# A hybrid decoder step on eight cores: each engine's order of pieces written out as a sequence of kinds

## The diff under test

The tables `PLACE`, `SHIFT` and `LATER` and the functions that made them (some 440 lines) are gone. In their place stands one text for each engine that names the kinds in their order, `ts*3` for three in a row; the indices within a kind count up, as before. In the new sequences VectorE's work on SBUF is placed apart from GpSimd's. The programs of the engines, which do the work of each piece, are the same.

```diff
-        def front(st):
...
-        PLACE = {p: k / 64 - 2 for k, (p, _) in enumerate(front(0))}
...
-        SHIFT = {
-            ("amat", 0): -0.133,
...
-        LATER = {
-            "PE": {
-                ("amat", 0): 0.078,
...
+        RANGES = {
+            "fin gf plt s_bh s_gn s_kk s_lora s_norm s_out s_pmix s_pool s_sig s_tr s_yT s_z xs": ((0, 1),),
+            "wl": ((0, 2),),
+            "dns rs ups": ((0, 4),),
+            "s_tok": ((0, 5),),
+            "band lora mixp s_st1 s_st2 wo": ((0, 8),),
+            "wi": ((0, 9),),
+            "amat gbn gfin gsq gvar norm out tr u w0 xl": ((0, 16),),
+            "h2 y": ((0, 17),),
+            "cum kk m pre sa sig x": ((0, 32),),
+            "ts": ((0, 112),),
+            "dn": ((0, 4), (0, 16),),
+            "neu": ((0, 16), (0, 6),),
+            "cd cu": ((1, 4), (0, 8),),
+            "lw": ((1, 4), (0, 16),),
+            "up": ((0, 4), (0, 4), (0, 8),),
+        OWN = {kind: [(kind,) + i for i in itertools.product(*(range(*r) for r in ranges))] for kinds, ranges in RANGES.items() for kind in kinds.split()}
...
+        OWN = {kind: [(kind,) + i for i in itertools.product(*(range(*r) for r in ranges))] for kinds, ranges in RANGES.items() for kind in kinds.split()}
+
+        RUN = {
...
+            "DVE": """
+                wi norm*2 wi wl ts*2 wi lora wi ts wl ts cum ts*3 wi cum ts neu pre wi ts pre wi*2 cum ts*3 wi cum ts*2 wo s_norm pre*2 norm tr wo amat norm neu wo ts lora s_tr ts neu s_z s_pool neu
+                ts neu cum ts*3 neu tr s_bh ts pre cum amat ts*2 m wo ts wo ts neu pre neu s_kk cum neu ts s_st1 ts*2 m neu norm cum gbn wo neu gvar norm pre neu pre neu amat ts wo*2 tr ts m neu gfin
...
+            "POOL": """
+                kk pre kk pre kk pre kk pre amat kk pre amat kk m pre s_st1 kk pre kk m pre amat m kk m pre kk amat s_st1 pre m kk pre kk m pre amat m s_st1 kk m pre kk pre amat kk m s_st1 pre m kk
+                pre amat m s_st1 m kk pre amat kk pre m s_st1 kk m pre kk pre amat s_st1 m*2 kk pre amat kk pre m*2 kk pre kk pre s_st1 amat m kk m pre kk pre kk amat m pre kk m pre amat m kk m pre kk
+                amat pre m kk m pre kk pre amat m amat m*5
+            """,
...
-        def in_order(late):
-
-            seq = sorted(PLACE, key=lambda p: PLACE[p] + SHIFT.get(shifted(p), 0.0) + late.get(shifted(p), 0.0))
-            own = {kind: iter(sorted(p for p in PLACE if p[0] == kind)) for kind in {p[0] for p in PLACE}}
-            return [next(own[p[0]]) for p in seq]
-
-        ORDERS = {engine: in_order(late) for engine, late in LATER.items()}
+        def in_order(run):
+            own = {kind: iter(pieces) for kind, pieces in OWN.items()}
+            kinds = [(word.split("*") + ["1"])[:2] for word in run.split()]
+            return [next(own[kind]) for kind, n in kinds for _ in range(int(n))]
+
+        ORDERS = {engine: in_order(run) for engine, run in RUN.items()}
```

More of the change, by code:

```diff
@@ L1 @@
+import itertools
 import numpy as np
@@ L460, in build_program @@
-        SAMPLE = {-1: [("s_norm", 0)] + [("s_tok", k) for k in range(5)] + [("s_tr", 0), ("s_z", 0), ("s_lora", 0), ("s_pool", 0), ("s_pmix", 0)], 0: [("s_bh", 0), ("s_sig", 0), ("s_kk", 0)],
-                  **{s + 1: [("s_st1", s), ("s_st2", s)] for s in range(8)}, 10: [("s_gn", 0)], 11: [("s_yT", 0)], 12: [("s_out", 0)]}
-        WOUTS = {-1: [("wo", c) for c in range(3)], 0: [("wo", c) for c in range(3, 8)]}
-        PLACE = {p: k / 64 - 2 for k, (p, _) in enumerate(front(0))}
[L467 to L471, removed]
@@ L473, in build_program @@
         TSEQ = [0, 1, 2, 3, NTILE] + list(range(4, NTILE))
         HSEQ = {t: n for n, t in enumerate(TSEQ)}
[L476 to L559, removed]
@@ new lines, in build_program @@
+        OWN = {kind: [(kind,) + i for i in itertools.product(*(range(*r) for r in ranges))] for kinds, ranges in RANGES.items() for kind in kinds.split()}
+        RUN = {
+            "SP": """
+                norm*2 s_tok wo norm wo*2 s_kk u s_tok*4 norm u*3 s_tr s_pool wo*3 norm wo s_st2 wo norm*2 out u s_st2 norm u s_st2 u out norm s_st2 out s_st2 out u norm out u norm*2 s_st2 norm u out
+                u s_st2 norm u out u out norm out u s_st2 norm u out s_gn out plt w0 u out xl w0 xl w0 xl w0 xl w0 xl w0 xl w0*2 out w0 xl w0 xl w0 xl w0 out w0 xl w0 out w0 out xl*3 lw*2 fin w0 xl*2
+                lw xl lw*22 gf lw*23 y*17
+            """,
+            "PE": """
+                norm*2 ts*2 sig ts*5 sig ts kk ts sig kk sig ts*3 kk ts*2 u*2 s_norm kk s_tok*3 tr norm s_tok amat norm band neu s_tok x neu ts*2 neu s_tr u*2 neu s_pool sig ts sig neu s_lora ts sig
+                ts*2 neu kk tr ts sa sig ts*3 amat m ts kk neu x mixp neu ts neu ts sa kk m ts neu band neu norm gvar gbn u norm x mixp neu kk u ts*2 amat sa neu m tr band neu gfin x neu ts sa gbn ts
+                neu sig m sig out kk neu sig x ts*2 neu ts sig amat kk ts neu tr mixp gvar ts*3 neu sa kk ts m gfin neu x ts sa neu gbn m neu out kk ts norm*2 neu gvar u x amat ts sa neu ts u gfin tr
+                ts*2 m neu sig x neu gbn sig ts sa neu sig m neu sig out kk ts gvar x neu band ts*2 sa amat kk ts*4 neu m neu ts x neu mixp gfin neu sa gbn kk m gvar neu out ts neu norm kk norm tr u
+                ts*2 x amat u ts neu tr sa ts s_pmix m neu sig gbn band x sig gfin sig*2 sa neu m kk neu out neu ts*2 neu ts gvar ts*2 amat kk ts neu x tr sa gbn ts m ts neu x ts neu mixp sa kk gfin
+                neu m out neu norm ts x gvar norm neu kk ts sa u ts u amat ts neu ts tr m gbn band neu x sig gfin sig sa neu m sig*2 out gvar ts*2 neu kk neu x amat ts*2 neu ts neu kk tr sa ts gbn ts
+                neu m gfin x ts neu sa ts kk mixp m kk ts neu out norm gvar norm neu x ts neu ts u sa amat m neu u ts tr band neu x gbn sa sig gfin ts m neu sig*3 neu x kk neu out ts gvar ts neu ts*3
+                sa amat kk ts*2 tr m ts neu mixp x neu gfin ts sa kk neu ts m neu norm kk out gvar neu norm u neu x amat sa u ts tr gbn ts neu m ts x band neu sig gbn sa ts sig s_yT neu sig*2 gfin m
+                neu kk out ts*2 neu x gvar ts neu ts*3 amat kk ts sa neu ts*2 m gbn neu ts x tr sa plt gfin kk m neu out neu kk neu*2 gvar x mixp sa amat gfin neu m neu s_out x gbn h2 sa neu m neu out
+                neu*2 tr amat x h2 gvar gbn tr sa h2 m h2 neu x neu sa gfin up out h2 neu m neu up neu up gvar neu x up h2 sa ups up m gbn h2 x sa h2 m gfin gvar up out gfin up*2 h2 fin out up*2 h2*2
+                dn*2 h2*2 dn*2 up*2 h2 up*2 h2 up*2 h2 dn*3 up*6 dn h2 up*3 dn up dn*2 up*2 dn up*6 dn*2 up*2 dn*2 up*2 ups up*2 dn up dn up dn up dn up*5 dn up dn*2 up dn up dns up*5 dn up dn up dn
+                up dn up*5 dn up*2 dn up dn*2 up*5 dn*2 ups up*4 dn*2 up*4 dn*2 dns up*2 dn*2 up*6 dn*3 ups up*2 dn up*8 dn*3 up*2 dn up*2 dns up*2 dn up*2 dn*3 up*6 dns dn up*2 xs dn up*2 dn*2 up*6
+                dn up dn*3 up*5 dn*4
+            """,
+            "DVE": """
+                wi norm*2 wi wl ts*2 wi lora wi ts wl ts cum ts*3 wi cum ts neu pre wi ts pre wi*2 cum ts*3 wi cum ts*2 wo s_norm pre*2 norm tr wo amat norm neu wo ts lora s_tr ts neu s_z s_pool neu
+                ts neu cum ts*3 neu tr s_bh ts pre cum amat ts*2 m wo ts wo ts neu pre neu s_kk cum neu ts s_st1 ts*2 m neu norm cum gbn wo neu gvar norm pre neu pre neu amat ts wo*2 tr ts m neu gfin
+                neu ts gbn lora ts s_st2 neu cum m out neu pre neu ts cum ts*2 amat ts pre s_st1 tr gvar ts neu ts cum ts neu s_st2 m ts neu gfin neu ts gbn cum pre out m neu ts norm neu pre norm amat
+                gvar ts neu lora s_st1 ts gfin tr ts m neu ts cum neu gbn neu m ts s_st2 out cum neu ts neu pre neu ts amat ts*2 cum pre gvar m ts neu ts*3 neu gfin m neu gbn pre cum s_st1 neu out ts
+                neu norm tr neu norm pre ts amat ts s_st2 gvar lora tr ts m ts neu s_pmix gbn s_st1 gfin cum neu s_st2 neu m out neu cum ts neu ts*2 pre gvar ts amat s_st1 ts*2 tr neu gbn pre m ts neu
+                cum ts*2 neu gfin neu pre m out neu norm cum ts norm neu s_st2 ts pre neu ts amat lora ts gvar s_st1 ts tr m gbn neu gfin cum s_st2 out m neu*2 ts*2 neu amat cum ts neu gvar ts pre ts
+                tr neu gbn ts pre m ts neu gfin cum ts*2 neu cum pre*2 m ts out norm neu norm neu*3 s_st1 gvar ts amat m ts lora tr ts neu gbn gfin ts neu m neu cum rs neu s_st2 out ts pre neu ts*2
+                cum ts amat ts gvar pre neu ts tr ts m cum ts neu gfin neu ts cum ts neu norm pre out pre neu norm m gvar neu amat s_gn neu tr ts lora m gbn ts*2 neu gbn s_yT ts neu gfin cum m neu out
+                rs ts cum neu ts pre ts neu ts gvar ts amat ts*2 neu pre cum ts m ts neu gbn ts tr plt gfin pre w0 m neu out neu cum neu w0 neu pre neu gvar amat gfin w0 neu m s_out w0 neu m gbn neu
+                w0 out neu h2 neu tr w0 amat h2 w0 tr gvar m h2 gbn h2 w0 gfin neu*3 out m h2 neu w0 neu*2 gvar up*3 w0 h2 up m gbn h2 w0 h2 gfin gvar m rs up*2 w0 gfin out w0 fin h2 out up*2 h2*2 ups
```

(25 more changed lines are left out.)

302 lines of the change are left out of this document (removed).

## The program it belongs to

```python
def _layer(x, ...):
    proj = rmsnorm(x, norm1_g) @ w_in                 # 1024 -> 2304 columns
    pool_out = pool_mixer(proj[..., :512], ...)       # trailing means 2/4/8/16, per-group map
    rwkv_out, S = rwkv7_mixer(proj[..., 512:], ...)   # 8 heads x 64
    x = x + concat([pool_out, rwkv_out]) @ w_out
    h2 = rmsnorm(x, norm2_g)
    return x + square(relu(h2 @ w_up)) @ w_down       # 1024 -> 4096 -> 1024

def step(S, inp):                                     # RWKV-7, over the tokens
    sa = einsum('bhvk,bhk->bhv', S, aa_t)
    S = S * w_t + sa[..., None] * bb_t + v_t[..., None] * k_t
    return S, einsum('bhvk,bhk->bhv', S, r_t)
```

## The kernel as it stood

| what | value |
|---|---|
| time, median of 3 runs | 1027.44 us (1026.35 to 1028.18) |
| span of the profiled execution, slowest core | 1030.4 us (cores from 1017.9 to 1030.4) |
| TensorE matmuls busy | 915.3 us (89%), x11747 |
| VectorE busy | 638.2 us (62%), x1306 |
| ScalarE busy | 532.5 us (52%), x1094 |
| GpSimd busy | 182.4 us (18%), x247 |
| chain that ended last | TensorE 65%, VectorE 12%, ScalarE 9%, issue 7%, DMA 6% |
| TensorE idle in 50 to 550 us and ended by VectorE | 33.1 us, the sum of 18 rows of the waits |
| the same, ended by ScalarE | 22.5 us, the sum of 10 rows |

### Profiler output for the unedited kernel

The page is one execution under the profiler, slowest core; times in us unless marked ns, Lnnn a source line. Parts: engine busy times, 40 slices in busy tenths (PEclk is TensorE's granted clock), DMA queues, the critical chain, the costliest instruction groups (busy, mean ns, idle before and its releaser), DMA issues.

```text
span 1030.4 us, 28721 instructions; the slowest of 8 cores (1017.9 to 1030.4 us)
## 1 busy us (share of the span) xinstructions
PE 915.3 (89%) x11747; PEld 535.6 (52%) x11824; DVE 638.2 (62%) x1306; ACT 532.5 (52%) x1094; POOL 182.4 (18%) x247
## 2 busy tenths in 40 slices
PE   2579798998987999998778899999999999999997
PEld 1346565675665766665455445444444444445443
DVE  3784988998899888988665454343324433323466
ACT  2567977787785878786455422411131122223255
POOL 0230434444435424333010000000000000000000
PEclk9779999999999999999888999999999999999999
DMA  8843222212004221032455832531132211100124
GB/s 242 235 154 126 66 76 82 94 64 85 23 24 145 74 74 44 3 98 79 151 166 183 253 115 69 182 104 42 62 123 77 87 42 41 41 21 2 62 85 183
DMA packets 38315, 99.94 MB, mean 97 GB/s; under 512 B 5372, under 2 KB 15514, under 8 KB 38170
## 3 DMA queue, kind: packets, MB, share of 16 engines
q1 hardware_dynamic: 38186, 98.11, 29.7%
HBM read 78.71 MB, written 19.85 MB: 96 GB/s over the span
## 4 chain that ended last, share of the span: by engine, by line
PE 65%; DVE 12%; ACT 9%; issue 7%; DMA 6%; SPq 1%; DVEq 0%; ACTq 0%
PE ps L1453 21%; PE ps L1433 20%; PE ps L1234 5%; PE ps L1414 3%; DMA stgm<-w_down 3%; PE ps L1191 3%; DMA stgw<-w_in 1%; PE ps L1393 1%; DVE WIN L1540 1%; DVE UB L1597 1%; DMA stgp<-g_lora_up 1%; PE ps L1327 1%; PE ps L1252 1%; ACT LW L1859 1%; PE ps L1315 1%
## 5 line engine op out<-in xcount | busy, mean ns | idle before, releaser
L1433 PE MATMUL ps<-H2T,WUP 128*128 128x512 bf16 x997 | 226.9, 379 | 1.6 <-issue 0.2
L1453 PE MATMUL ps<-WDN,actT 128*128 128x512 bf16 x1003 | 225.8, 379 | 2.7 <-ACT WDN L1788 1.6
L1890 ACT ACTIVATE rl<-ps 128x512 bf16<-128x512 f32 x128 | 74.3, 594 | 267.5 <-DVE actT L1657 144.5
L1453 PEld LDWEIGHTS ps<-WDN,actT 128*128 128x128 bf16 x1024 | 99.9, 98 | 121.7 <-issue 2.1
L1433 PEld LDWEIGHTS ps<-H2T,WUP 128*128 128x128 bf16 x1024 | 99.4, 98 | 117.7 <-issue 0.6
L1671 DVE SCALAR_TENSOR_TENSOR X<-ps,rs,X 128x512 f32<-128x512 f32 x128 | 93.1, 747 | 92.5 <-PE ps L1453 92.4
L1657 DVE TENSOR_TENSOR actT<-rl 128x512 bf16<-128x512 bf16 x128 | 52.7, 423 | 155.9 <-PE ps L1453 102.1
L1234 PE MATMUL ps<-hT,WIN 128*128 128x257 bf16 x896 | 123.9, 287 | 27.0 <-DVE hT L1510 8.0
L1234 PEld LDWEIGHTS ps<-hT,WIN 128*128 128x128 bf16 x896 | 86.1, 102 | 54.2 <-issue 16.4
L1820 ACT ACTIVATE TMP<-ps,pder 128x256 f32<-128x256 f32 x112 | 51.7, 472 | 50.2 <-PE ps L1234 49.7
L1602 DVE TENSOR_TENSOR QB<-ps,QB 128x512 bf16<-128x512 f32 x80 | 54.7, 683 | 14.8 <-PE ps L1327 14.7
(11 more groups left out here) (260 smaller groups left out, 1620.9 us busy)
## 6 DMA issues: line engine op xcount, KB each, us to landing
stgm<-w_up SPq DMA_DIRECT2D x32, 512.0 KB, 3.9
stgm<-w_down SPq DMA_DIRECT2D x32, 512.0 KB, 4.2
stgw<-w_in SPq DMA_DIRECT2D x9, 1024.0 KB, 11.2
xin<-x SPq DMA_DIRECT2D x16, 512.0 KB, 4.8
xo<-x SPq DMA_DIRECT2D x16, 512.0 KB, 3.7
x<-xo SPq DMA_DIRECT2D x16, 512.0 KB, 3.0
X<-x SPq DMA_DIRECT2D x16, 512.0 KB, 5.5
y<-X SPq DMA_DIRECT2D x16, 512.0 KB, 2.7
```

Of the source, the lines that this page charges most:

```text
L1433: o = pe.matmul(pb[:, :], lhsT=WUP[fb % 2][:, c, fc * 128:(fc + 1) * 128], rhs=H2T[g][:, c, :], start=(c == 0), stop=(c == 7))
L1453: o = pe.matmul(pb[:, :], lhsT=actT[:, fc, k * 128:(k + 1) * 128], rhs=WDN[fb % 2][:, fc, dh * 512:(dh + 1) * 512], start=(fc == 0), stop= ...
L1890: act.activation(out=rl[o % 2][:, :], in_=PS[B.bank(p)][:, :], func=AF.Relu)._wait_ge(*PE_UP.at(o, "p")).then_inc(ACT_UP.sem, 1)
```

## On the chip

The edit saved 1.7% of the run time.

The changed kernel took 1010.44 us (median of 4 runs, 1008.54 to 1011.96), the kernel before 1027.18 us (4 runs, 1026.35 to 1028.18): a ratio of 0.9827 with a 95% interval of 0.9803 to 0.9851. That is 16.7 us less by these medians and 17.8 us by the ratio, whose interval spans 15.3 to 20.2 us: about four times the 4.4 us that were forecast.

What follows compares the result with a forecast made beforehand. TensorE and VectorE, both about 90% busy, were taken to share the mixer's limit. Of some 20 us VectorE loses, half returns and about 4 to 5 us reach the end: 1027.4 - 4.4 = 1023.0 us, range 1012 to 1033 us.

Steps and rivals of the forecast that it cites:

- What can move is TensorE's idle time in the mixer, of which 33.1 us ends with a VectorE result: Mixer, about 50 to 550 us: only TensorE's idle time can shrink; VectorE results end 33.1 us of it.
- The first 50 us wait mostly for weights: Start of the kernel: the first 50 us mostly wait for weights; no gain was counted there.
- the clock in the middle of the mixer: Middle of the mixer: the clock is granted at 0.98 there, so it adds little.
- VectorE gets back 10 of 20 us of stretch: Mixer: meeting GpSimd costs VectorE some 20 us over seven forms of about 3 us each; half, 10 us, is recovered.
- 4 to 5 us reach the end: Mixer to end: VectorE sets TensorE's pace only in part of the gaps, so about 4 to 5 us are saved.
- The MLP gives nothing back: MLP, some 430 us: TensorE is busy 198.84 of 200 us, so it can give back almost nothing.
- The way to the other side: Mixer: moved VectorE pieces reach TensorE later, 0.25 us at each of 32 heads, 8 us, 1035 us; chance of slower 0.24.

## Review

### Why the prediction was wrong

The direction was right, the size was not: 1023.0 us was forecast, between 1012 and 1033 us, and 1010.4 us was measured.

**The main cause.** The new order of all engines' work brings TensorE through the first quarter of the kernel sooner, and most of this has nothing to do with VectorE and GpSimd being apart. Two pairs of runs show it.

- Where: with the new order up to the recurrence's eleventh step (about 250 us) and the old one after it, the kernel took 1012.0 us, 15.1 us less than before by the ratio 0.9853. With the old order up to there and the new one after it, it gained 5.0 us.
- Not by separation: when GpSimd's four operations of a head were cut to an eighth in both orders, so that there was little left to separate, the kernels with the two orders were still 12.8 us apart, give or take some 5 us, of the 17.8 us of the change.

The cores reach the recurrence's first step at 104.2 us instead of 117.2 us and the eleventh at 250.0 instead of 262.8 us. Up to that eleventh step TensorE's idle time is 49.8 us where it was 59.4 us, 9.6 us less. Its busy time is 4.1 us less for about the same work; the part of it spent at half clock fell from 22.4 to 12.2 us, which costs half of that, 5.1 us less (medians of the cores, which do not add up exactly). This split is read from the traces, and waits and clock were not varied one without the other. Which of the moved pieces matter most was not isolated.

**The step that failed** is "What can move is TensorE's idle time in the mixer, of which 33.1 us ends with a VectorE result". It took the change for the separation of two engines and priced nothing else, while every engine had got a new order. The table ahead of the prediction held 22.5 us of waits ended by ScalarE in the same stretch; the runs show that they fell by 16.0 us (23.9 to 7.9), more than VectorE's own (33.0 to 24.9, 8.1 us), while those put down to issue rose by 9.1 us. From 50 us to the eleventh step, where the gain is made, ScalarE's fell from 12.1 to 3.0 us and VectorE's from 14.6 to 11.5 us.

**"The first 50 us wait mostly for weights"** was true: the transfers of the input weights (29.9%) and of the gate's weights (22.6%) are half of the chain of work there. But it drew the eye from what comes next: from 60 to 80 us the granted clock was 0.84 before and 1.00 after. The Trainium skill, "TensorE: Matmul & The Clock Gate", section "What's actually happening", says that the throttled clock is the default and that activity releases it. The traces agree: at 40 to 60 us TensorE was busy 9.53 of 20 us at 0.56 before, 10.97 us at 0.66 after, and the busier one had its full clock back sooner. The prediction looked at the clock in the middle of the mixer only, at 0.98. Even there the spells at half clock between 110 and 450 us, 17.1 us before (median of the cores), are gone on seven of the eight cores; the slowest core still has 6.8 us.

**VectorE gets back 10 of 20 us of stretch** (what its instructions take above the tenth percentile of their own kind). For the seven forms that were named (the scan, KKN, Bb, two ART, BT, Mb) this was nearly exact: they held 18.9 us before and hold 9.4 us after. All other instructions rose from 9.2 to 11.8 us, which the prediction did not foresee, so that the whole went from 28.1 to 21.0 us, 7.1 us less.

**"4 to 5 us reach the end"** held for that part: with GpSimd's four operations cut to an eighth in the old order, 14.0 us of stretch were worth 7.9 us, which prices 7.1 us at 4.0 us, an estimate. And as the orders were still 12.8 us apart with them cut in both, some 5 us are left for the separation.

**The MLP gives nothing back**: right. Between the first and the last down product the kernel took 436.8 us before and 438.0 us after.

**The way to the other side**, VectorE pieces that come too late for TensorE, did not happen: the waits that VectorE ended fell. That the order of VectorE's pieces can cost that much shows in the kernel with the new order up to the recurrence's first step only and the old one after it: three conversions of weights and a scan came shortly before that step, and a lead of 10 us was gone (ratio 1.0012).

### What to carry to other kernels

When a change replaces the order of all engines, sum the waits of the engine that sets the end by every releaser and stage, and ask for each what the new order does to it; the purpose that is named for a change covers one of them. Compare two traces by when they reach the same pieces, and count the work ahead of each: a lead that is there after a tenth of the kernel names the stage at once. A splice of two orders is a fair test only where nearly the same pieces lie ahead of the cut in both: a cut with four pieces of difference on TensorE lost a lead of 10 us, one with a single piece lost none.

### What the runs showed of the hardware

A VectorE operation with both inputs in SBUF can be held up for most of a GpSimd operation: Bb (a product of two SBUF tiles) took 424 ns at least, 426 in the median and 1378 at most, and the longest one started 0.36 us after a GpSimd operation of 1.46 us. QB, with one input in PSUM, showed nothing of this: 38 of its 80 runs overlap a GpSimd operation (median of the cores), and it took 658, 683 and 692 ns (least, median, most). The Trainium skill, "SBUF — State Buffer", section "Who interferes with whom", says that a VectorE instruction with two SBUF inputs contends with a GpSimd instruction that reads SBUF, and that issue order decides who blocks. The trace agrees: GpSimd's operation came first and had 1.46 - 0.36 = 1.10 us to go when this Bb began, and Bb took 1.38 us, 0.28 us beyond that end. A wait for all of the 1.10 us and then its own 0.43 us would have been 1.53 us, so it was not held up quite to the end.

I had not expected so low a price: VectorE is busy 91 of 100 us in the mixer, and yet a microsecond of it was worth 0.56 us in the old order and, by 0.9827 - 0.9798 = 0.29% or 3.0 us for 8.3 us of stretch, 0.36 us in the new one; the intervals of these two ratios overlap, so that the second price is uncertain.
